# Output projection moved out of attention into a stage of its own, in three float32r passes

**Trace summary.** The page is one execution under the profiler, slowest core; times in us unless marked ns, Lnnn a source line. Parts: engine busy times, 40 slices in busy tenths (PEclk is TensorE's granted clock), DMA queues, the critical chain, the costliest instruction groups (busy, mean ns, idle before and its releaser), DMA issues.

```text
span 1707.4 us, 23915 instructions
## 1 busy us (share of the span) xinstructions
PE 1561.9 (91%) x8999; PEld 1297.4 (76%) x9019; DVE 749.9 (44%) x1751; ACT 547.8 (32%) x1134; POOL 393.7 (23%) x335
## 2 busy tenths in 40 slices
PE   5699999995788989998769999999999999999996
PEld 2486899994344555555439999999999999999995
DVE  0603799996856665565460312213022130311305
ACT  1735322212355565565362111122111211212112
POOL 0511111110011111011146221323223132231325
PEclk9999999996699999999779999999999999999998
DMA  8310357615333444242251201102111011110006
GB/s 273 99 44 26 107 170 225 188 65 184 102 102 114 129 116 142 88 127 57 69 175 57 67 26 49 49 25 59 40 49 49 25 49 49 49 43 30 0 1 123
DMA packets 148567, 146.94 MB, mean 86 GB/s; under 512 B 12125, under 2 KB 129182, under 8 KB 148490
## 3 DMA queue, kind: packets, MB, share of 16 engines
q1 hardware_dynamic: 147258, 141.46, 28.0%
q0 software_dynamic: 1232, 4.46, 1.4%
HBM read 126.60 MB, written 19.29 MB: 85 GB/s over the span
## 4 chain that ended last, share of the span: by engine, by line
PE 84%; DVE 5%; issue 3%; ACT 3%; DMA 2%; POOL 2%; SPq 1%; POOLq 0%; DVEq 0%; ACTq 0%
PE S L1951 31%; PE PJ L1707 15%; PE T L1966 11%; PE PJ L1870 7%; PE PJ L1966 5%; PE S L1809 4%; PE T L1787 2%; PE PJ L1911 2%; PE PJ L1914 2%; DMA ada_more<-in_w_ada 1%; DVE sc L1511 1%; PE S L1656 1%; PE S L1726 1%; DVE scrap L1338 1%; ACT aT L1120 1%
## 5 line engine op out<-in xcount | busy, mean ns | idle before, releaser
L1951 PE MATMUL S<-h2h,gh 128*128 128x352 f32 (+1 forms) x1056 | 346.6, 328 | 2.0 <-DVE top L1594 2.0
L1951 PE MATMUL S<-h2h,gl 128*128 128x352 f32 (+1 forms) x1056 | 345.9, 328 | 0.0
L1951 PE MATMUL S<-h2l,gh 128*128 128x352 f32 (+1 forms) x1056 | 345.6, 327 | 0.0
L1619 DVE TENSOR_TENSOR hv<-sg,S 128x352 f32<-128x352 f32 (+1 forms) x66 | 35.1, 532 | 496.5 <-ACT sg L1250 496.5
L1951 PEld LDWEIGHTS S<-h2h,gh 128*128 128x128 f32 x1056 | 198.8, 188 | 2.6 <-issue 2.2
L1951 PEld LDWEIGHTS S<-h2l,gh 128*128 128x128 f32 x1056 | 199.5, 189 | 0.4
L1951 PEld LDWEIGHTS S<-h2h,gl 128*128 128x128 f32 x1056 | 198.5, 188 | 0.0
L1338 DVE TENSOR_SCALAR_CACHE_REDUCE scrap<-work,cand 128x384 uint8<-128x384 f32 (+6 forms) x217 | 180.1, 884 | 1.1
L1707 PE MATMUL PJ<-hTh,wh 128*128 128x352 f32 (+3 forms) x504 | 168.9, 335 | 0.0
L1707 PE MATMUL PJ<-hTh,wl 128*128 128x352 f32 (+3 forms) x504 | 166.0, 329 | 0.0
L1707 PE MATMUL PJ<-hTl,wh 128*128 128x352 f32 (+3 forms) x504 | 166.0, 329 | 0.0
(11 more groups left out here) (207 smaller groups left out, 2406.3 us busy)
## 6 DMA issues: line engine op xcount, KB each, us to landing
graw<-in_w_gu SPq DMA_DIRECT2D x44, 512.0 KB, 4.9
ada<-in_w_ada SPq DMA_DIRECT2D x20, 1024.0 KB, 7.6
draw<-in_w_down SPq DMA_DIRECT2D x22, 512.0 KB, 3.3
wraw<-in_w_in SPq DMA_DIRECT2D x20, 512.0 KB, 5.5
q_scratch<-qst SPq DMA_DIRECT2D x8, 544.0 KB, 2.9
xin<-in_x_p SPq DMA_DIRECT2D x8, 512.0 KB, 3.5
ada_more<-in_w_ada SPq DMA_DIRECT2D x4, 1024.0 KB, 12.3
xt<-in_x_p SPq DMA_DIRECT2D x8, 512.0 KB, 4.8
```

The lines of the kernel that those rows point to most:

```text
L1951: last = pe.matmul(S[u % 2][:, 512 * part:512 * part + n], wp[:, slot, k, 128 * part:128 * part + 128], hp[:, k, c0:c0 + n], start=(k == 0 ...
```

**Timings so far.**

- profiled execution, time: 1709.16 us
- its span: 1707.4 us
- TensorE busy: 1561.9 us (91%)
- VectorE / ScalarE / GpSimd busy: 749.9 / 547.8 / 393.7 us
- mean granted TensorE clock: 0.964
- out projection `L1870` PE, PJ<-wout,oT: 134.8 us busy, 144 float32 matmuls in 288 records
- 460 to 820 us: PE busy by 40 us: 33.3, 35.6, 36.6, 36.9, 36.9, 36.0, 36.5, 38.5, 35.1
- 852 to 900 us (row preparation): PE, DVE, ACT, POOL busy: 32.2, 30.0, 32.1, 22.7 of 48, clock 0.72
- share of the chain that ended last: PE 84%; `L1951` 31%, `L1870` 7%

**Task.**

```python
def layer(x, c, past, l, lp, tab):            # 1024 + 64 rows, D = 1024
    ...
    h = rms_norm(x, g_pre_mix) * (1 + sc1) + sh1
    m, new_rows = token_mix(h, past, w_in, w_out, lam, lam_init, g_subln, tab)  # attention(h) @ w_out
    x = x + ga1 * rms_norm(m, g_post_mix)
    h = rms_norm(x, g_pre_ffn) * (1 + sc2) + sh2
    x = x + ga2 * rms_norm(swiglu(h, w_gate_up, w_down), g_post_ffn)            # D_FF = 2816
    return x, new_rows
```

**Modification.**

`w_out` is loaded while tile 8 is in attention and split there into a high and a low part, one of eight blocks a slot (ScalarE and GpSimd). The attention output of all nine tiles stays in SBUF. The float32 products leave the slots. After attention a loop of ticks does, for each tile, the split of its attention output (high on ScalarE, low on VectorE), 48 float32r matmuls into one of two double PSUM banks, norm, gate, residual and second norm straight from that bank, and the transposes and split for the FFN two ticks later. The residual rows are stored but no longer loaded again. The last tile's transposes run after the first of the FFN's 66 chunks of gate and up products. SBUF is laid out anew for this; keys and values of the prompt and of the other group get arrays of their own.

```diff
-            def out_projection(t, half, part):
-                ...
-                if 2 * t + half:
-                    pe.wait_ge(m_out, 2 * t + half)
-                ...
-            def out_products(t, half, blocks):
-                r = rows_of(t)
-                for k in blocks:
-                    last = pe.matmul(PJ[1][0:r, :], oT[:, t % 2, k, 0:r], wout[:, k, 512 * half:512 * half + 512],
-                                     start=(k == 0), stop=(k == KB - 1))
-                ...
-                if out_part(slot):
-                    out_projection(*out_part(slot))
...
+            def out_products(t, half):
...
+                pe.wait_ge(m_scaled, t - 1)
+                for k in range(KB):
+                    if t == 0 and half == 0:
+                        pe.wait_ge(ow_lo, k + 1)
+                    cols_ = slice(512 * half, 512 * half + 512)
+                    for p, (op, wp) in enumerate(((oTh[:, t % 2], oweh), (oTh[:, t % 2], owel), (oTl[t], oweh))):
+                        last = pe.matmul(OUT[t % 2][0:r, cols_], op[:, k, 0:r], wp[:, k, cols_],
+                                         start=(k == 0 and p == 0), stop=(k == KB - 1 and p == 2))
+                if half:
+                    last.then_inc(m_done, 1)
...
+            for tick in range(NT):
+                out_products(tick, 0)
+                if tick >= 2:
+                    turn_rows(tick - 2)
+                out_products(tick, 1)
+            turn_rows(NT - 2)
...
                     if first and slot == 0:
+                        if c == 1:
+                            turn_rows(NT - 1)
+                            pe.wait_ge(m_scaled, NT)
...
# ScalarE, in slots 67 to 74, and then the stage
+                if 0 <= slot - SPLIT_SLOT < KB:
+                    split_out(slot - SPLIT_SLOT)
...
+            high_out(0)
+            for tick in range(NT + 2):
+                t = tick - 1
+                if 0 <= t < NT:
+                    square_m(t)
+                if tick + 1 < NT:
+                    high_out(tick + 1)
+                if 0 <= t < NT:
+                    square_x2(t)
+                if tick >= 2:
+                    high_rows2(tick - 2)
...
# VectorE
+            low_out(0)
+            for tick in range(NT + 2):
+                t = tick - 1
+                if 0 <= t < NT:
+                    gated(t)
+                if tick + 1 < NT:
+                    low_out(tick + 1)
+                if tick >= 2:
+                    modulate2(tick - 2)
...
+                if 0 <= t < NT:
+                    scale2(t)
...
# the queue of loads: w_out in tile 8's attention
+                if t == NT - 1 and j >= 4:
+                    k = j - 4
+                    if k == 0:
+                        sp.wait_ge(pv_done, 8 * (NT - 1))
+                        sp.wait_ge(keep_ready, rank_count(NT - 1, 1))
+                    sp.dma_start(owraw[:, k, :], I["w_out"][128 * k:128 * k + 128, :]).then_inc(ld_wout[k], 16)
```

More of the change, by code:

```diff
@@ L269, in then @@
             return place(name, shape, dt, (base[0] + 31) // 32 * 32)
[L272 to L277, removed]
+        kTp = place("kTp", [128, NH_D, SEQ], F32, 0)
+        skDp = then("skDp", [128, 2, SEQ])
+        vsbp_off = base[0]
+        work = place("work", [128, WORK_N], F32, 45312)
+        kTd = place("kTd", [128, NH_D, KEYS - SEQ], F32, ARENA - 7680)
+        skDd = then("skDd", [128, 2, KEYS - SEQ])
+        ada = place("ada", [128, 2, KB, ADA_W], F32, vsbp_off)
+        vT = then("vT", [128, TOK])
+        adarow = place("adarow", [128, ADA_W], F32, 63488)
+        csil = then("csil", [128, KB, 32])
+        hTh = place("hTh", [128, KB, TOK], F32R, 65536)
         hTl = then("hTl", [128, KB, TOK], F32R)
-        ada = then("ada", [128, 2, KB, ADA_W])
         wraw = then("wraw", [128, 2, KB, 128])
@@ L305, in build @@
         tab = then("tab", [BUCKETS, 12])
-        vsb = place("vsb", [128, 11, 640], F32, shared_end)
-        ering_off = (base[0] + 31) // 32 * 32
-        ering = then("ering", [128, 4, 1024])
+        scrap = place("scrap", [128, WORK_N], mybir.dt.uint8, 168448)
+        vsbp = place("vsbp", [128, 8, 640], F32, vsbp_off)
+        eq = place("eq", [128, 1024], BF16, 63488)
+        scrap2 = place("scrap2", [128, 1024], mybir.dt.uint8, 63488)
+        ering = place("ering", [128, 4, 1024], F32, 65536)
         sc = then("sc", [128, 3, 2, 1024])
         aT = then("aT", [128, 2, 8, 128])
-        wout = then("wout", [128, KB, D])
-        oT = then("oT", [128, 2, KB, 128])
-        qt = then("qt", [128, 2, 8, 128])
+        eqT = then("eqT", [128, 8, 128], BF16)
+        oT = [then(f"oT{t}", [128, KB, rows_of(t)]) for t in range(NT)]
         keep = then("keep", [128, 2, 1024], BF16)
[L317 to L320, removed]
         ob = then("ob", [128, 2, 128])
         obj = then("obj", [128, 128], BF16)
[L323 to L327, removed]
         upto = then("upto", [128, 1024], BF16)
+        qt = place("qt", [128, 2, 8, 128], F32, 159744)
+        vsbd = place("vsbd", [128, 3, 640], F32, 175616)
         nmax = sb("nmax", [128, 4, 2])
@@ L334, in build @@
         mss = sb("mss", [128, 2, NT])
[L337 to L343, removed]
+        oweh = place("oweh", [128, KB, D], F32R, 0)
+        owraw = place("owraw", [128, KB, D], F32, 32768)
+        owel = place("owel", [128, KB, D], F32R, 32768)
+        oTl = []
+        base[0] = 116736
+        for t in range(NT):
+            oTl.append(then(f"oTl{t}", [128, KB, rows_of(t)], F32R))
+        h2h = place("h2h", [128, KB, TOK], F32R, 65536)
+        msb = then("msb", [128, 2, D])
+        v2 = then("v2", [128, 2, KB, 128])
+        assert base[0] == 116736
+        h2l = place("h2l", [128, KB, TOK], F32R, 151552)
+        oTh = then("oTh", [128, 2, KB, 128], F32R)
+        xt = then("xt", [128, 2, D])
+        gate1 = then("gate1", [128, D])
+        yacc = place("yacc", [128, NT, D], F32, 0)
         draw = then("draw", [128, 2, D])
@@ L346, in build @@
         dl = then("dl", [128, 2, D], F32R)
-        ah = then("ah", [128, 2, TOK], F32R)
+        sg = then("sg", [128, 2, 384])
+        assert base[0] <= 65536
+        gh0 = place("gh0", [128, KB, 256], F32R, 124928)
+        graw = [place("graw0", [128, KB, 256], F32, 116736), place("graw1", [128, KB, 256], F32, 141312)]
+        gh = [gh0, place("gh1", [128, KB, 256], F32R, 100352)]
+        gl = [place("gl0", [128, KB, 256], F32R, 133120), place("gl1", [128, KB, 256], F32R, 108544)]
+        ah = place("ah", [128, 2, TOK], F32R, 186368)
         al = then("al", [128, 2, TOK], F32R)
-        sg = then("sg", [128, 2, 384])
         hv = then("hv", [128, 2, 384])
[L352 to L356, removed]
+        gate2 = place("gate2", [128, 2, D], F32, 65536)
         S = [ps(f"S{m}", 1024) for m in range(2)]
         T = [ps(f"T{m}", 512) for m in range(2)]
-        PJ = [ps(f"PJ{m}", 512) for m in range(2)]
+        PJW = ps("PJ", 1024)
+        PJ = [PJW[:, 0:512], PJW[:, 512:1024]]
+        OUT = [S[1], PJW]
         YB = [T[0], T[1], PJ[0]]
@@ L405, in build @@
         ld_xt = [sem(f"ld_xt{i}") for i in range(2)]
-        ld_wout = sem("ld_wout")
+        ld_wout = [sem(f"ld_wout{k}") for k in range(KB)]
+        ow_hi = sem("ow_hi")
+        ow_lo = sem("ow_lo")
+        o_hi = sem("o_hi")
+        o_lo = sem("o_lo")
         ld_gate1 = sem("ld_gate1")
@@ L432, in build @@
         x2_rms = sem("x2_rms")
-        x2_stored = sem("x2_stored")
+        x2_stored = [sem(f"x2_stored{i}") for i in range(2)]
         ld_params = sem("ld_params")
@@ L520, in key_pieces, with keys_at @@
             return [(0, c0, SEQ - c0), (SEQ - c0, SEQ + PAST, c0 + n - SEQ)]
+        def keys_at(prompt, decode, part, h, k, n):
+            return prompt[part, h, k:k + n] if k < SEQ else decode[part, h, k - SEQ:k - SEQ + n]
         def nat_source(b, t):
@@ L735, in store_x2 @@
                 sp.wait_ge(x2_ready, t + 1)
[L736 to L761, removed]
+                sp.dma_start(y_out(t), msb[0:r, t % 2, :]).then_inc(x2_stored[t % 2], 16)
             def load_gu(slot, j):
                 for part in range(2):
-                    sp.dma_start(graw[:, slot, :, 128 * part:128 * part + 128],
+                    sp.dma_start(graw[slot][:, :, 128 * part:128 * part + 128],
                                  w_gate_up[:, :, bass.ds(FF * part + 128 * j, 128)]).then_inc(ld_g[slot], 16)
@@ L769, in load_down @@
                 sp.dma_start(draw[:, slot, :], I["w_down"][bass.ds(128 * j, 128), :]).then_inc(ld_d[slot], 16)
[L771 to L776, removed]
+            sp.wait_ge(qk_done, 2 * NSTEPS)
+            sp.wait_ge(g_stored, 16)
+            load_rows(0)
+            load_rows(1)
+            load_gate1(0)
+            for t in range(NT):
+                store_x2(t)
+                if t + 2 < NT:
+                    load_rows(t + 2)
                 if t == 4:
-                    sp.wait_ge(pv_done, NSTEPS)
```

(169 more changed lines are left out.)

89 lines of the change are left out of this document (42 added, 47 removed).

**Predicted.** The prediction took TensorE to set the pace where the change acts. Attention 81 us less and the stage 64 us more sum to -17 us, so 1704.5 becomes about 1687 us, expected between 1664 and 1708 us.

**After the run.** About level: a run takes 0.47% less time than it did.

The median is 1697.77 us (1696.95 to 1701.36), against 1706.55 us for the kernel before on the same chips; the ratio is 0.9953, 95% interval 0.9941 to 0.9965. By the medians that is 8.8 us less, by the ratio 8.0 (17.5 were forecast). The profiled execution took 1697.77 us, its span is 1696.0 us, 11.4 less than the span before.

A forecast was written before the change was run, and what follows sets the result against it.

The forecast's parts named there:

- Attention becomes 81 us shorter: Attention: 116 us of TensorE projection work removed, 80% or 93 us returned, 12 us given back, so 81 us less.
- The share of 80%: Attention slots: of 116 us of TensorE projection work removed, 80% comes back as time, 93 us.
- The clock comes up later in the first tiles: First tiles of attention, already at half clock: without the products the clock rises later; part of 12 us given back.
- 12 had been set aside: Attention: 12 us given back for the later clock in first tiles and ScalarE waiting on `w_out` blocks in tile 8.
- ScalarE's waits for the blocks of `w_out`: Tile 8 of attention: ScalarE waits on blocks of `w_out`; shares the 12 us given back with the later clock.
- The way to a slower kernel that I named: Short and middle attention tiles: TensorE at clock 0.50, only 50 of 116 us return, about 1718 us; slower by over 0.3%: 0.16.
- The stage costs 64 us more: Between attention and FFN: a new stage of 122 us replaces a stretch of 58 us, 64 us more.
- Products of nine tiles: New stage: 48 float32r matmuls a tile take 10.9 us, nine tiles 98 us.
- Transposes: New stage: eight tiles of transposes at 2.1 us each make 17 us.
- 3 us for the first split: Start of the new stage: splitting the first tile takes 3 us.
- The vector engines stay hidden: New stage: vector engines need about 6 us in a tick of 13 us, so they add no time.
- the FFN itself does not change: FFN after the new stage: its time stays as before, no term in the sum.

**Why the forecast had the right sign and the wrong size.**

**The main cause.** The gain is the difference of two large terms. Taking the output projection out of the attention slots ended attention 85 us earlier (847.25 to 762.07). Doing it as a stage of its own lengthened the way from attention's end to the FFN's first down product by 73.5 us (98.6 to 172.1). Of the two parts of the change only the cheaper passes pay: with the stage kept but one float32 matmul in place of three float32r ones the kernel took 1720.08 us, 0.7% above before, and with the three float32r matmuls put in the old slots, without low parts and without the stage, it took 1684.05 us, 1.5% below before. The move costs about 12 us, the passes give it back with 21 us in the stage. With the passes in both places the move costs 14 us by the profiled spans (1696.0 against 1681.9), the low parts, which only the stage makes, among them. The reason is in the shares. TensorE's projection work of 119.5 us in the slots returned 85 us (71%), tile 8's splits of `w_out` included. In the stage TensorE has no gap from its first product to its last, so the 100.7 us of products cost all of their time there. Of a small cut in the slots all came back: with the passes in the old slots TensorE lost 21 us there, and attention ended 23 us earlier.

**Attention becomes 81 us shorter: held.** Cut at the same softmax step as in the forecast (838.64 and 753.91) it is 84.7 us. The share of 80% was close: with seven eighths of the products left out of the old slots and all norm work kept, attention ended 78.3 us earlier for 99 us of TensorE, 79%. So it was TensorE's products, and not the norm work, that made the slots long.

**The clock comes up later in the first tiles: held, and small.** In tile 1's stretch the granted clock fell from 0.89 to 0.67, and in the last tile's from 0.85 to 0.61; in the six tiles between it stayed at 1.00. Tile 1 became 7.5 us shorter and tile 8 by 8.9, where the tiles 2 to 7 gained 10.6 to 11.9 of their 14.0 us of projection. Against the mean of those six, 11.3 us, the two lack about 6 us, where 12 had been set aside. In tile 8 the clock is not alone: three VectorE operations that take 0.2 to 0.4 us took 1.7 to 2.4 us, each ending within 0.2 us of a GpSimd low part of `w_out` of 2.3 us that ran beside it. The forecast had named ScalarE's waits for the blocks of `w_out` instead. The way to a slower kernel that I named, half clock also in the middle tiles, did not come.

**The stage costs 64 us more: this step failed, it cost 73.** Between the same cuts it is 934.14 - 753.91 = 180.2 us after against 945.83 - 838.64 = 107.2 before. The terms, one by one:

- Products of nine tiles: 98 us forecast, and 13.67 + 8 x 10.88 = 100.7 measured, the half clock of the first tile among it, for which I had put 4 us extra. Right.
- Transposes: 2.1 us a tile forecast, 0.87 us measured, so 7 us and not 17. The row that I took it from was at half clock (0.50 from 884 to 892 us before), and in the new stage the clock is 1.00. The same chain had a tile's transposes in 1.02 us at 864.35, at clock 1.00. Ten us too much.
- Missing: the cut was at a softmax step, from which attention needs another 8.2 us to drain (753.91 to 762.07). I began the stage there with 3 us for the first split. Eight us too little. The old stage had these steps in its 58 us.
- "The vector engines stay hidden" and "the FFN itself does not change": wrong at the joint of the two, for which the forecast had no term. In the steady ticks TensorE never waits (GpSimd, the busiest of the others, works 50.8 of 107.9 us), but after the last transposes it waits 4.0 us for GpSimd's low part of the first gate and up weights, runs the first chunk in 10.64 us where the six chunks of the old kernel's first group had a mean of 8.2, then waits 3.4 us more before 900.31, for a product that needs ScalarE's late SiLU, and loses another us to the clock. The first group's gate and up products take 934.14 - 877.79 = 56.4 us, 0.65 of transposes among them, where they took 49.3. Eleven us too little.

That the ten us and the eleven nearly cancel is luck; what is left is the drain. With attention 84.7 us shorter and the stage 73.0 us longer the traces give 11.7 us, where 17 were forecast. The profiled spans differ by 11.4 us and the medians by 8.8, so some 3 us of the gap between forecast and result lie in the choice of the execution that was profiled.

**What the waits at the joint hang on.** With the first slot's split a tick earlier the kernel took 1694.41 us (ratio to before 0.9922, where the changed kernel has 0.9953), and the way from the first product of the stage to the first down product fell from 168.4 to 165.1 us. With the load queue and ScalarE's first SiLU moved forward as well it was 163.5 us; VectorE's product waited for a credit that GpSimd posted late, and the total was no better (0.9930), as attention ended 4 us later in that kernel. With that credit first the total was 0.9911, the way 163.6 us. So the early split gained 3.3 us and the next edits 1.6 us more; the credit alone gained nothing, and the intervals of the ratios (0.9909 to 0.9936, and 0.9895 to 0.9928) overlap. Each time another wait took the place: the last tile's norm and ScalarE's SiLU, then the credit in GpSimd's order, then GpSimd's product behind its clearing of the FFN's accumulator. These are about 5 of the 11 us; that the others can be had is not shown.

The Trainium skill, "PSUM — Partial Sum Buffer", section "Engine vs sequencer instructions", has the queues of ScalarE, VectorE and GpSimd as strict first in, first out; the late credit agrees with it. The Trainium skill, "FP8 and Floating Point Precision", section "TensorE Precision Notes", counts four passes for a true float32 product. The runs agree: a float32 matmul of 512 columns took 0.858 us and a float32r one 0.227 us, a ratio of 3.8, so three float32r passes take 0.79 of the time of one float32 product.

**What to carry to other kernels.**

Price a move out of an interleaved loop as two terms: what the loop gives back (here all of a cut of 21 us, but 79% of one of 99 us and 71% of one of 119.5 us, though TensorE was 90% busy in it) and what the new stage costs (all of it, plus a joint at each end); a cheaper form of the same work is best tried in its old place first. Take each duration for a new stage from a row at the clock that the stage will have, and cut before and after at a point where the pipeline is empty. Where two stages meet, write down each engine's fixed order of instructions, the small ones that only post a semaphore too: one of them behind a 4.5 us split held VectorE for 10 us. To move one piece up is not yet a gain: with that one posted first the time from the stage's start to the first down product stayed at 163.6 us, as the next piece held TensorE in its place.

**What the runs showed of the hardware that was not expected.**

After a wait of TensorE the granted clock fell in some places and not in others, and the length of the wait alone does not tell which. In the changed kernel it was 0.53 from 878 to 884 us behind a wait of 4.0 us, and 0.60 from 900 to 904 behind one of 3.4 us, where it had been 1.00 before each. In the kernel with load queue and ScalarE reordered it stayed at 1.00 behind one of 3.2 us; with the credits posted first it was 0.70 from 912 to 916 behind one of 2.0 us that ended at 910.86. These two stretches:

```profile
900.00:904.00 4.00, 3.51 (x20) 3.54 (x21) 0.78 (x2) 0.50 (x1) 4.00 (x1) 1.00 0.75 207
912.00:916.00 4.00, 4.00 (x20) 4.00 (x19) 0.00 (x0) 0.00 (x0) 4.00 (x2) 0.70 0.04 13
```

The chunk of 48 matmuls behind the 4.0 us wait took 10.64 us, and at 0.161 us each, the pace of the matmuls that follow at 1.00, it would have taken 7.7: the wait cost 2.9 us more than itself. Behind the other two waits the last 192 matmuls before the first down product took 33.83 us in the changed kernel and 32.25 where the clock stayed at 1.00.

A VectorE operation of 0.28 us on 64 x 128 values took 2.35 us when a GpSimd subtraction of 128 x 1024 values began 0.06 us before it, and both ended within 0.1 us of each other.
